# Two neighbouring weight units loaded by one transfer of 1 MB, into raw buffers given out in pairs

**Trace summary.** One profiled execution on the slowest core, in us unless ns is written; L12 is line 12 of the kernel. 1 busy time (PEld: TensorE's weight loads), 2 busy tenths in 40 slices (PEclk: granted clock), 3 DMA queues, 4 the chain that ended last, 5 costly groups with the idle time before them and its releaser, 6 DMA issues.

```text
span 788.8 us, 9188 instructions; the slowest of 8 cores (784.4 to 788.8 us)
## 1 busy us (share of the span) xinstructions
PE 770.9 (98%) x3520; PEld 568.3 (72%) x3520; DVE 537.3 (68%) x608; ACT 419.4 (53%) x529; POOL 50.8 (6%) x52
## 2 busy tenths in 40 slices
PE   8999999999999999999999989999999999999987
PEld 7888888888888888888876556675556755547774
DVE  4565454553544636446667698898898989988877
ACT  5441231322322223225565688787787778767875
POOL 2400000000000000003250110000100000000000
PEclk9999999999999999999999999999999999999998
DMA  8993222223323233231457599999999999999995
GB/s 252 343 332 123 103 97 95 87 100 107 105 83 101 86 107 107 81 107 54 151 198 227 165 333 340 327 336 324 338 333 328 342 316 345 322 344 323 336 337 161
DMA packets 48193, 171.47 MB, mean 217 GB/s; under 512 B 5759, under 2 KB 6098, under 8 KB 48148
## 3 DMA queue, kind: packets, MB, share of 16 engines
q1 hardware_dynamic: 47860, 170.57, 64.7%
q10 hardware_dynamic: 288, 0.30, 0.3%
HBM read 170.59 MB, written 0.26 MB: 217 GB/s over the span
## 4 chain that ended last, share of the span: by engine, by line
PE 77%; DVE 10%; DMA 8%; ACT 2%; issue 1%; POOL 0%; ACTq 0%; DVEq 0%; POOLq 0%
PE ps L532 15%; PE ps L531 15%; PE ps L530 15%; PE ps L537 10%; PE ps L538 10%; PE ps L539 10%; DMA raw<-stream 7%; DVE wlo L1262 3%; DVE split_more L1262 2%; PE ps L525 1%; DMA x<-x_in 1%; DVE gx L1270 1%; ACT gx L983 1%; DVE x L1335 1%; PE ps L554 1%
## 5 line engine op out<-in xcount | busy, mean ns | idle before, releaser
L928 ACT ACTIVATE whi<-raw 128x1024 fp32r<-128x1024 f32 x173 | 179.3, 1055 | 246.8 <-PE ps L532 226.2
L1262 DVE TENSOR_TENSOR wlo<-raw,whi 128x1024 fp32r<-128x1024 f32 x173 | 210.7, 1239 | 19.5 <-ACT whi L928 19.4
L530 PE MATMUL ps<-gx,whi 128*128 128x512 f32 x348 | 135.9, 391 | 0.0
L532 PE MATMUL ps<-gx,wlo 128*128 128x512 f32 x348 | 135.4, 389 | 0.0
L531 PE MATMUL ps<-gx,whi 128*128 128x512 f32 x348 | 135.4, 389 | 0.0
L1262 DVE TENSOR_TENSOR split_more<-raw,split_more 128x1024 fp32r<-128x1024 f32 x64 | 76.2, 1216 | 0.3 <-ACT split_more L928 0.2
L531 PEld LDWEIGHTS ps<-gx,whi 128*128 128x128 f32 x348 | 65.3, 188 | 13.8 <-issue 0.2
L530 PEld LDWEIGHTS ps<-gx,whi 128*128 128x128 f32 x348 | 65.3, 188 | 13.8 <-issue 0.2
L532 PEld LDWEIGHTS ps<-gx,wlo 128*128 128x128 f32 x348 | 65.3, 188 | 13.5
L928 ACT ACTIVATE split_more<-raw 128x1024 fp32r<-128x1024 f32 x64 | 66.1, 1052 | 5.8 <-PE ps L539 3.1
L530 PE MATMUL ps<-h,whi 128*128 128x512 f32 x176 | 68.5, 389 | 0.0
(11 more groups left out here) (220 smaller groups left out, 1240.3 us busy)
## 6 DMA issues: line engine op xcount, KB each, us to landing
raw<-stream SPq DMA_DIRECT2D x241, 512.0 KB, 14.1
raw_more<-stream SPq DMA_DIRECT2D x78, 512.0 KB, 18.1
x<-x_in SPq DMA_DIRECT2D x3, 512.0 KB, 12.3
raw<-stream SPq DMA_DIRECT2D x2, 256.0 KB, 5.7
x<-x_in ACTq DMA_DIRECT2D x1, 256.0 KB, 7.0
x<-x_in SPq DMA_DIRECT2D x1, 256.0 KB, 8.1
pool_w<-w_pool SPq DMA_DIRECT2D x1, 256.0 KB
out<-x_tok SPq DMA_DIRECT2D x2, 128.0 KB, 2.3
```

The lines of the kernel that those rows point to most:

```text
L530: pe.matmul(dst, hi, moving_hi, start=begin, stop=False)
L532: return pe.matmul(dst, lo, moving_hi, start=False, stop=end)
L928: act.activation(split_unit(u)[0], raw_unit(u), ACT.Copy).then_inc(hi_done, 1)
L1262: dve.tensor_tensor(lo, raw_unit(u), hi, ALU.subtract).then_inc(lo_done, 1)
```

**Timings so far.**

| | before |
|---|---|
| median of three runs | 794.77 us |
| the profiled execution | 790.63 us, span of its slowest core 788.8 us |
| busy: TensorE, VectorE, ScalarE | 770.9, 537.3, 419.4 us |
| moved by the DMA engines | 171.47 MB, mean 217 GB/s |
| loads of 512 KB into `raw`, median issue to landing | 241, 14.1 us |
| loads of 512 KB into `raw_more`, median issue to landing | 78, 18.1 us |

**Reference program.**

```python
# D_MODEL = 1024, SEQ = 512, D_FF = 2816, DEPTH = 2
def swiglu(h, w_gate, w_up, w_down):
    return (jax.nn.silu(h @ w_gate) * (h @ w_up)) @ w_down

for l in range(DEPTH):
    x = x + 0.5 * swiglu(rms_norm(x, ffn1_norm[l]), ffn1_w_gate[l], ffn1_w_up[l], ffn1_w_down[l])
    h = rms_norm(x, mix_norm[l])
    i = l // 2
    if l % 2 == 0:      # differential attention beside a multi-scale pool
        x = x + even_mixer(h, even_w_in[i], even_w_out[i], ...)
    else:               # gated short convolution
        x = x + odd_mixer(h, odd_w_in[i], conv_w[i], odd_w_out[i])
    x = x + 0.5 * swiglu(rms_norm(x, ffn2_norm[l]), ffn2_w_gate[l], ffn2_w_up[l], ffn2_w_down[l])
```

**Patch.** Units 2p and 2p+1 now lie side by side in device memory for each partition (8 KB). From unit 4 on they are loaded by one transfer of 1 MB into two neighbouring raw buffers, whose waits are both taken before it is issued; it has one semaphore, that of the pair's first buffer. The ring is built of pairs: with pairs 0 to 9 in `raw` and 10 to 14 in `raw_more`, the first extra ones come in the order 10, 11, an old pair, 12, 13, an old pair, and so on. Units 0 to 3 are loaded one by one as before. The splitting and the products keep their order.

```diff
 def raw_slots():
+    first_extra, pairs = FIRST_EXTRA // 2, RAW // 2
+    ring = []
+    for i in range(0, GX_SLOTS // 2, 2):
+        ring += [pairs + i, pairs + i + 1, i // 2]
+    ring += list(range(GX_SLOTS // 4, BEFORE_X // 2)) + [pairs + GX_SLOTS // 2] + list(range(BEFORE_X // 2, pairs))
...
-    for u in range(UNITS):
-        slot = u % RAW if u < FIRST_EXTRA else ring[(u - FIRST_EXTRA) % len(ring)]
...
+    for p in range(UNITS // 2):
+        slot = p % pairs if p < first_extra else ring[(p - first_extra) % len(ring)]
+        if p >= first_extra and slot < pairs:
+            slot = (slot + first_extra) % pairs
+        for i in range(2):
+            slots.append(2 * slot + i)
+            uses.append(count.get(slot, 0))
+            before.append(last[slot] + i if slot in last else None)
...
+        def landed(u):
+            slot = raw_slot[u]
+            return raw_in[slot if u < len(FIRST_KS) else slot - slot % 2], 16 * (raw_use[u] + 1)
...
-                if slot_before[u] in WHOLE:
-                    sp.wait_ge(w_used, slot_before[u] + 1)
-                elif slot_before[u] is not None:
-                    sp.wait_ge(lo_done, split_count[slot_before[u]])
...
-                sp.dma_start(raw_unit(u), stream[u]).then_inc(raw_in[raw_slot[u]], 16)
+                sp.dma_start(raw_unit(u), stream[u // 2, :, u % 2, :]).then_inc(raw_in[raw_slot[u]], 16)
+
+            def load_pair(u):
+                for before in slot_before[u:u + 2]:
+                    if before in WHOLE:
+                        sp.wait_ge(w_used, before + 1)
+                    elif before is not None:
+                        sp.wait_ge(lo_done, split_count[before])
+                slot = raw_slot[u]
+                if slot_before[u] is None and slot >= RAW:
+                    if slot < RAW + GX_SLOTS:
+                        sp.wait_ge(w_used, U_V + (slot - RAW) // 2 + 1)
+                    else:
+                        sp.wait_ge(o_ps, HEADS)
+                both = raw[:, slot:slot + 2, :] if slot < RAW else raw_more[:, slot - RAW:slot - RAW + 2, :]
+                sp.dma_start(both, stream[u // 2]).then_inc(raw_in[slot], 16)
...
-            for u in range(4, UNITS):
-                load(u)
+            for u in range(len(FIRST_KS), UNITS, 2):
+                load_pair(u)
...
                 if u in WHOLE:
-                    pe.wait_ge(raw_in[raw_slot[u]], 16 * (raw_use[u] + 1))
+                    pe.wait_ge(*landed(u))
...
-                    act.wait_ge(raw_in[raw_slot[u]], 16 * (raw_use[u] + 1))
+                    act.wait_ge(*landed(u))
...
-    stream = np.empty((UNITS, P, UNIT), np.float32)
+    stream = np.empty((UNITS // 2, P, 2, UNIT), np.float32)
```

More of the change, by code:

```diff
@@ L214, in raw_slots @@
 def raw_slots():
+    first_extra, pairs = FIRST_EXTRA // 2, RAW // 2
[3 more added lines that the diff above has]
+    ring += list(range(GX_SLOTS // 4, BEFORE_X // 2)) + [pairs + GX_SLOTS // 2] + list(range(BEFORE_X // 2, pairs))
     slots, uses, before = [], [], []
     last, count = {}, {}
[L219 to L223, removed]
-    for u in range(UNITS):
-        slot = u % RAW if u < FIRST_EXTRA else ring[(u - FIRST_EXTRA) % len(ring)]
-        slots.append(slot)
-        uses.append(count.get(slot, 0))
-        before.append(last.get(slot))
+    for p in range(UNITS // 2):
[6 more added lines that the diff above has]
+            before.append(last[slot] + i if slot in last else None)
         count[slot] = count.get(slot, 0) + 1
-        last[slot] = u
+        last[slot] = 2 * p
     return slots, uses, before
@@ L445, in x_blocks @@
                 sp.dma_start(x[:, own, :], x_in[:, own, :]).then_inc(x_in_done[i], 16)
-            sp.dma_start(raw_unit(0)[:, 0:CHUNK], stream[0, :, 0:CHUNK]).then_inc(first_half, 16)
-            sp.dma_start(raw_unit(0)[:, CHUNK:], stream[0, :, CHUNK:]).then_inc(raw_in[raw_slot[0]], 16)
+            sp.dma_start(raw_unit(0)[:, 0:CHUNK], stream[0, :, 0, 0:CHUNK]).then_inc(first_half, 16)
+            sp.dma_start(raw_unit(0)[:, CHUNK:], stream[0, :, 0, CHUNK:]).then_inc(raw_in[raw_slot[0]], 16)
             x_blocks(1)
@@ L1615, in lay_out @@
         for name, layer, k, col, width in blocks:
-            stream[u, :, at:at + width] = w[name][layer, k * P:(k + 1) * P, col:col + width]
+            stream[u // 2, :, u % 2, at:at + width] = w[name][layer, k * P:(k + 1) * P, col:col + width]
             at += width
```

**Forecast.** From about 453 us the weight stream was taken to bound the kernel. Rate -3.3, release +0.8 and tail +1.1 gave about -1.4 us; with chances towards a better rate, 791 us, between 781 and 801; within 2% with 0.84.

**After the run.** New time over old: 0.9977, so close to no change.

Over 20 executions of each, the kernel after the change takes 793.12 us (median; 791.52 to 794.99) and the kernel before 795.62 us on the same chip. The means of the others are 793.3 us after the change and 795.1 us before. The ratio is 0.9977, with a 95% interval of 0.9967 to 0.9986: faster by 0.23%, about 1.8 us. The profiled execution after the change took 794.99 us, at the long end of its kernel's; that of before, 790.63 us, is shorter than any of the 20. So the two traces are read stage by stage, not by their ends.

A forecast was written before the change was run, and what follows sets the result against it.

The forecast's parts named there:

- The rate: Weight stream from 453 to 781 us: 8 KB rows raise the late rate by 1%, about 3.3 us gained.
- The release of buffers: Where the stream starts: a pair waits for both former units, delaying it at most one unit (1.6 us); 0.8 us taken.
- The tail: After the last landing: both units of the last pair land together, so one more split follows, about 1.1 us.
- with a tail of the chances towards a better rate: Last step from the sum, about -1.4 us, to the forecast of 791 us; no separate size given.
- The sum of the three terms: Whole kernel: -3.3 (rate) + 0.8 (release) + 1.1 (tail), about -1.4 us.
- The feared opposite: Coarser release opens gaps of about a unit at ten points where VectorE is late, rate unchanged: 811 us; slower by over 2%: 0.06.

**Why the prediction was right in its direction and wrong in its size.**

The main cause of the measured 0.23% (1.8 us; means of 793.3 against 795.1 us): rows of 8 KB raise the late rate of the weight stream from 333 to 339 GB/s, worth about 5.6 us by estimate, and most of that is given back, in three places, by the same change.

The rate. The prediction took 1%, 3.3 us, arguing that the late rate was bound by more than the length of a row. It is bound by more (rows of 8 KB stop at 339 GB/s), but the gain is 1.8%: the 106 MB still to come after 460 us take 106.2/333 - 106.2/339, about 5.6 us less. One premise was read too roughly: at 20 to 40 us, where rows of 4 KB ran at 345 GB/s, only VectorE and ScalarE were less busy than late; TensorE was busy for all 20 us and GpSimd for 9.22. With the same 1 MB transfers and pairs but rows of 4 KB, the rate was 334 GB/s and the kernel 0.5% slower than before, so it is the row and hardly the size of the transfer that helps. The Trainium skill, "DMA: Bandwidth & Descriptors", section "Measured (HBM→SBUF, 128 partitions, SWDGE, issued from GpSimd)", advises transfers of at least 1 MiB; here, with many loads queued, doubling the transfer to that size without longer rows brought 332 to 334 GB/s on one chip. The Trainium skill, "HBM Reference", section "Specifications (TRN2)", gives about 358 GB/s for each core; the 339 GB/s measured lie under it.

The start, which the prediction left out. It took the first four units, still loaded singly, as unchanged. But their rows of 4 KB now lie at a pitch of 8 KB, and on most cores the first loads land later. The first piece of the token input, queued beside them, lands on core 1 after 9.96 us in place of 7.03. Here is the chain of waits in the first 14 us, before and then after:

```profile
1.15 7.03 DMA x<-x_in
...
8.27 0.73 ACT gx L936
```

```profile
1.17 9.96 DMA x<-x_in
...
11.22 0.73 ACT gx L950
```

From there TensorE is the limit (it is busy for all 340 us from 20 to 360 us in both traces), and nothing catches up until the last FFN. The first matmul of that one on core 1, before and after:

```profile
695.76 0.50 PE ps L554
```

```profile
698.60 0.51 PE ps L568
```

A delay of 2.95 us at the start (8.27 to 11.22) is one of 2.84 us there. This also says where a faster stream can pay: at 470 to 750 us TensorE is busy for 278.3 of 280 us in both kernels, which leaves a faster stream little to shorten there; it shortens the end, where the chain on core 1 hangs on loads (from 716.54 us on before, from 746.76 us on after). With those four units laid without gaps again, the cores' spans fell from 784.9 to 783.0 us in the median and from 784.4 to 783.0 us in the mean. The late start also comes on some cores and not on others, and the metric takes the slowest: on another chip the mean over the cores' spans fell by 3.0 us (791.1 to 788.1), the time only by 1.9.

The release of buffers. The prediction put it at 0.8 us, at most one unit, where the stream starts, because a pair waits for both of its former units. The place was right, but that wait is the smaller part: with single loads in the order of the pairs, unit 110 was issued 1.8 us earlier, and it is issued 7.8 us later than before. The rest is a step that was not read in the diff. The old ring moved the buffers of two unsplit units, which come free late, behind others; the ring of pairs does not. SyncE then waits 14.3 us in one piece (5.7 before), and 62.8 MB in place of 64.0 have landed at 460 us, with the clocks of the traces set to agree at the end of the sixth split. With the old order and single loads there, and pairs everywhere else, the kernel took 0.9944 of before's time beside 0.9976, which is 2.5 us; by the mean of the cores' spans it is 1.4 us. Pairs with rows of 4 KB, which start as early as before, agree: they took 3.7 us more than before, about 2.6 of it beyond the tail, and 1.6 by the mean of the spans.

The tail. Put at 1.1 us, one more split behind the last landing; measured 1.13 us (8.02 to 9.15 us). Right.

The forecast. What failed in the number was the last step, from a sum of -1.4 us to 791 us, 3.8 us under the 794.77 us of before: it added 2.4 us "with a tail of the chances towards a better rate", with no row behind it, and 1.8 us were measured. The better rate came, but the start and the entry took most of its gain. The sum of the three terms, -1.4 us, is near the measured -1.8 us by luck: its errors offset each other, 2.3 us too little gained by the rate against 1.4 to 1.9 us at the start and 0.6 to 1.7 us at the entry not seen.

The feared opposite, gaps in the stream wherever VectorE is late and a time of 811 us, did not come: the DMA share stays at 1.00 from 470 to 750 us.

What stays open. -5.6 (rate), +1.4 to 1.9 (start), +1.4 to 2.5 (entry) and +1.1 (tail) add up to between -1.7 and -0.1 us; where the kernel before takes 795 us, 1.8 to 1.9 us less were measured, twice, and 3.0 us less in the mean of the cores. The terms do not close the sum. All three traces of the kernel before are of executions near 790 us. Its rows of 4 KB may stream more slowly where it takes 795 us, so that the rate's term is larger there; no trace shows that. On a chip where it takes 791 us, the kernel after was not run unchanged; with its last two units loaded singly it streamed at 340 GB/s beside 332, and took 0.9996 of before's time, no clear gain.

**What to carry to other kernels.**

A faster transfer is worth something only from the point where the chain of waits hangs on it; before that, look at what the edit does to the moment at which the stream starts and to the order in which buffers come free. When a layout is changed for the many large loads, follow the few small ones that read the same array: they decide the start, and where compute is the limit behind it, as here, a late start stays (2.95 us at the first FFN were still 2.84 us at the last). When buffers are grouped, follow the order in which the single ones came free. And the number to forecast is the sum of the terms; an optimistic rest belongs into the range.

**What the runs showed of the hardware.**

- Rows of 8 KB in place of 4 KB raised a saturated stream from 332 or 333 to 338 or 339 GB/s on every core, with TensorE, ScalarE and VectorE as busy as before; on another chip pairing transfers without longer rows gave 334 GB/s on core 1, beside 332 before and 340 with rows of 8 KB.
- Single loads of 4 KB rows at a pitch of 8 KB slowed the first 20 us on most cores, from 238 to 251 GB/s to 214 to 224 GB/s on six of eight; without the gaps all eight were at 243 to 255 GB/s. Why two cores were spared (251 and 252 GB/s) was not tried.
